# Pairs of squared channel chunks added on GpSimd ahead of a norm's ones-matmuls

## The edit

GpSimd adds the squares of chunks 2q and 2q + 1 in place, and TensorE then sums four chunks in the place of eight. GpSimd's program walks the same list of steps as the other engines; ahead of a norm's adds it issues the weight loads whose buffer is freed by a unit that stands ahead of that norm on TensorE.

```diff
         def ones_sum(key, n):
             b = take(("nrm",) + key, act_ln)
             pe.wait_ge(const_made, "ones")
-            for k in range(8):
-                if k % 2 == 0:
-                    pe.wait_ge(sq_made, key + (k // 2,))
-                ins = t.matmul(b[:, 0:n], lhsT=ones1[:], rhs=sq[:, k, 0:n], start=(k == 0), stop=(k == 7))
+            for q in range(4):
+                pe.wait_ge(paired, key + (q,))
+                ins = t.matmul(b[:, 0:n], lhsT=ones1[:], rhs=sq[:, 2 * q, 0:n], start=(q == 0), stop=(q == 3))
             ins.then_inc(*group.mark(("nrm",) + key))
...
+        def add_pairs(key, n):
+
+            while 4 <= sent[0] < NBLK and group.count(blk_end.get(sent[0] - 4)) < group.count(("nrm",) + key):
+                fetch(sent[0])
+            for q in range(4):
+                pool.wait_ge(sq_made, key + (q,))
+                g.tensor_tensor(out=sq[:, 2 * q, 0:n], in0=sq[:, 2 * q, 0:n], in1=sq[:, 2 * q + 1, 0:n],
+                                op=ALU.add).then_inc(*paired.mark(key + (q,)))
+
+        def norms(steps):
+            for step in steps:
+                if step[0] == "nrm":
+                    add_pairs(step[1:], NS[step[2]])
+                elif step[0] == "kvn":
+                    add_pairs(("kv",), 256)
+
         fetch(3)
         g.dma_start(out=poolw[:], in_=pool_w[:, :]).then_inc(*poolw_in.mark("poolw"))
+        norms(ffn_steps(1))
+        norms(mix_steps())
         fetch(B_AT["xq"][1])
...
         for step in attention_steps():
-            if step[0] == "smp":
+            if step[0] == "nrm":
+                for q in range(4):
+                    key, n = step[1:], NS[step[2]]
+                    pool.wait_ge(sq_made, key + (q,))
+                    g.tensor_tensor(out=sq[:, 2 * q, 0:n], in0=sq[:, 2 * q, 0:n], in1=sq[:, 2 * q + 1, 0:n],
+                                    op=ALU.add).then_inc(*paired.mark(key + (q,)))
+            elif step[0] == "smp":
                 n = step[1]
...
+        norms(ffn_steps(2))
         fetch(NBLK)
```

More of the change, by code:

```diff
@@ L334, in build_program @@
     sq_made = Tally(sem("act_square_done"))
+    paired = Tally(sem("pool_pair_done"))
     act_ln = Tally(sem("act_ln_done"))
@@ L354, in build_program @@
     y_st = Tally(sem("dma_y_out"), 16)
-    tallies = [group, act_out, dve_out, sq_made, act_ln, rstd_made, h_made, act_copy, dve_step, mixed, const_made, kv_made,
+    tallies = [group, act_out, dve_out, sq_made, paired, act_ln, rstd_made, h_made, act_copy, dve_step, mixed, const_made, kv_made,
                init_in, poolw_in, mem_in, st_in, kv_st, st_st, y_st] + w_in + x0_in + x_in + k_in + v_in
```

## The computation

```
def _rms(x, g):
    xf = x.astype(jnp.float32)
    y = xf * lax.rsqrt(jnp.mean(xf * xf, axis=-1, keepdims=True) + EPS)
    return (y * g.astype(jnp.float32)).astype(x.dtype)

x = _swiglu_half(x, g_ffn1, w_ffn1_in, w_ffn1_out)      # _rms, two products, + x
z = _rms(x, g_mix) @ w_mix_in
...                                                     # trailing windows, short convolution
x = x + jnp.concatenate([p, cb * yc], axis=-1) @ w_mix_out
x = _cross_attn(x, g_xq, w_xq, w_xo, mem_k, mem_v)      # _rms(x) @ w_xq; mem_k, mem_v from _rms(mem)
x = _swiglu_half(x, g_ffn2, w_ffn2_in, w_ffn2_out)
y = _rms(x, g_final)
```

## Baseline

| | before |
|---|---|
| median of 3 runs | 1465.15 us |
| profiled execution, its own time | 1466.04 us |
| its span (slowest core; others 1457.2 and up) | 1464.5 us |
| TensorE matmul busy | 1384.6 us, 95% |
| VectorE busy | 573.5 us, 39% |
| ScalarE busy | 375.7 us, 26% |
| GpSimd busy | 43.1 us, 3%, all of it DMA issues |
| ones-matmuls (L393) | 208, 47.7 us busy |
| mean granted TensorE clock of the cores | 0.992 to 0.994 |

### One profiled run, no edit

One profiled execution on the slowest core, in us unless ns is written; L12 is line 12 of the kernel. 1 busy time (PEld: TensorE's weight loads), 2 busy tenths in 40 slices (PEclk: granted clock), 3 DMA queues, 4 the chain that ended last, 5 costly groups with the idle time before them and its releaser, 6 DMA issues.

```text
span 1464.5 us, 21516 instructions; the slowest of 8 cores (1457.2 to 1464.5 us)
## 1 busy us (share of the span) xinstructions
PE 1384.6 (95%) x7948; PEld 737.4 (50%) x7948; DVE 573.5 (39%) x1021; ACT 375.7 (26%) x719; POOL 43.1 (3%) x85
## 2 busy tenths in 40 slices
PE   0799999999999999799999989999999999999996
PEld 0345555555555554445555655555555555555553
DVE  0432532224222256676663235642342224322265
ACT  1633011110111134443334444331101110011132
POOL 0000000000000000000100111000000000000000
PEclk9999999999999999999999999999999999999998
DMA  9611172130721303000725697122122111311024
GB/s 162 223 22 30 30 128 45 30 58 1 133 40 30 58 17 58 16 1 15 123 37 100 117 149 127 29 51 50 30 42 46 29 30 30 58 30 30 0 96 149
DMA packets 25699, 89.74 MB, mean 61 GB/s; under 512 B 3584, under 2 KB 14976, under 8 KB 19584
## 3 DMA queue, kind: packets, MB, share of 16 engines
q0 software_dynamic: 11664, 66.20, 26.2%
q1 hardware_dynamic: 13360, 22.12, 4.6%
q10 hardware_dynamic: 576, 0.07, 0.0%
HBM read 142.97 MB, written 11.60 MB: 106 GB/s over the span
## 4 chain that ended last, share of the span: by engine, by line
PE 85%; DVE 5%; DMA 4%; ACT 2%; issue 2%; DVEq 0%; SPq 0%; ACTq 0%; POOL 0%; POOLq 0%
PE ps L404 79%; DMA xT<-x 3%; PE ps L393 2%; DVE Z L899 2%; DMA Z<-cv 1%; DVE sq L872 1%; DVE hT L774 1%; ACT sq L590 1%; PE ps L499 1%; PE ps L510 1%; DVE xT L774 1%; DVE Z L861 0%; PE ps L422 0%; PE ps L433 0%; PE ps L491 0%
## 5 line engine op out<-in xcount | busy, mean ns | idle before, releaser
L404 PE MATMUL ps<-hT,wsl 128*128 128x440 bf16 (+1 forms) x4800 | 898.2, 348 | 2.4 <-DMA wsl<-wts 1.6
L404 PEld LDWEIGHTS ps<-hT,wsl 128*128 128x128 bf16 x4800 | 469.7, 98 | 417.0 <-issue 10.2
L404 PE MATMUL ps<-U,wsl 128*128 128x440 bf16 (+1 forms) x2080 | 385.6, 347 | 0.0
L837 DVE TENSOR_TENSOR U<-ps,sg 128x440 bf16<-128x440 f32 (+1 forms) x220 | 134.1, 612 | 479.9 <-PE ps L404 477.0
L404 PEld LDWEIGHTS ps<-U,wsl 128*128 128x128 bf16 x2080 | 203.5, 98 | 178.8
L633 ACT ACTIVATE sg<-ps 128x440 f32<-128x440 f32 (+1 forms) x220 | 117.2, 533 | 599.3 <-PE ps L404 595.9
L795 DVE SCALAR_TENSOR_TENSOR xT<-ps,xT 128x440 f32<-128x440 f32 (+1 forms) x240 | 143.6, 610 | 137.1 <-PE ps L404 136.6
L774 DVE SCALAR_TENSOR_TENSOR hT<-xT,gains_sb,rstd 128x440 bf16<-128x440 f32 (+1 forms) x160 | 95.0, 667 | 101.5 <-ACT rstd L607 101.5
L590 ACT ACTIVATE sq<-xT 128x880 bf16<-128x880 f32 (+1 forms) x100 | 88.9, 921 | 127.2 <-DVE xT L795 56.9
L393 PE MATMUL ps<-sq,ones 128*128 128x440 bf16 (+2 forms) x208 | 47.7, 359 | 48.5 <-ACT sq L590 47.9
L994 POOL DMA_DIRECT2D wsl<-wts x48 | 25.5, 532 | 1144.2 <-PE ps L404 1005.3
(11 more groups left out here) (62 smaller groups left out, 317.4 us busy)
## 6 DMA issues: line engine op xcount, KB each, us to landing
wsl<-wts POOLq DMA_DIRECT2D x44, 1024.0 KB, 9.7
Z<-ck POOLq DMA_DIRECT2D x16, 512.0 KB, 6.7
Z<-cv POOLq DMA_DIRECT2D x16, 512.0 KB, 8.7
xT<-x SPq DMA_DIRECT2D x4, 1760.0 KB, 33.4
y<-xT SPq DMA_DIRECT2D x8, 880.0 KB, 3.9
wsl<-wts POOLq DMA_DIRECT2D x4, 768.0 KB, 7.4
xT<-x SPq DMA_DIRECT2D x4, 416.0 KB, 14.6
y<-xT SPq DMA_DIRECT2D x2, 832.0 KB, 3.7
```

The source lines that it names most:

```text
L404: ins = t.matmul(b[:, 0:n], lhsT=wsl[blk % 4][:, k * 512 + col:k * 512 + col + 128], rhs=rhs[:, k, C0[s]:C0[s] + n], start=(k == 0), stop= ...
L837: v.tensor_tensor(out=U[:, jl, c0:c0 + n], in0=bank(key)[:, 0:n], in1=sg[sgs.index.get(key, 0)][:, 0:n], op=ALU.mult).then_inc(*dve_out.ma ...
```

## Expected

It took TensorE, busy 95% of the span, to bound the kernel. Halving gave -13.4 us and waits +12 to 27 us, so -1 to +14 us, middle about +5.5: 1470.5 us, range 1461 to 1481.

## Timing with the edit

Slower: a run takes 2.1% more time than it did.

The changed kernel takes 1496.42 us (median of 4, 1495.37 to 1496.74); the kernel before, on the same chip, 1465.41 us. The ratio is 1.021, 95% interval 1.0198 to 1.0222: 31.0 us slower.

A forecast was written before the change was run, and what follows sets the result against it.

The forecast's parts named there:

- the places that it named: Norms where TensorE was to wait: five first, the memory, the last, two behind weight loads, and some behind cache loads in attention.
- 12 to 27 us: Sum of all added costs: seven norms 5 to 11 us, two behind weight loads 7 to 12, cache loads 0 to 4.
- The add's length: One GpSimd add between each pair of squares and its ones-matmul, bounded by 0.6 to 1.2 us on 440 columns.
- Seven norms whose squares TensorE waits for in any case: Five first norms, the memory norm and the last: one add plus lag each, 0.7 to 1.7 us, together 5 to 11 us.
- 11 for 12 us: Upper end of the cost summed for the seven norms that wait for ScalarE's squares, given as 11 us.
- Two norms behind a weight load: Fourth norms ahead of the mix and of attention: TensorE stands 3.6 to 6 us at each, 7 to 12 us together.
- cache loads up to 4 us: Norms behind cache loads in attention were to add 0 to 4 us.
- 7 to 16 us: Costs behind loads: 7 to 12 us at two norms behind weight loads, 0 to 4 us behind cache loads.
- Halving the ones-matmuls at 18 norms: Where squares are ready long before, four ones-matmuls instead of eight were to save 0.745 us per norm, 13.4 us together.
- a middle of 5.5: Middle of the forecast sum of -1 to +14 us against the kernel before, given as about +5.5 us.

## Afterwards

### Why the prediction was wrong

The prediction said 1470.5 us, slower with a chance of 0.62; the kernel took 1496.4 us, 31 us more than before. The direction was right, and the places that it named do wait; the size was not right. The main cause of the outcome is TensorE's waits for GpSimd's adds, and the slow clock behind them: with the weight and cache loads put behind the adds, and the norms whose squares TensorE waits for anyway done without adds, the kernel took 1459.2 us, 7.8 us less than the kernel before. So the waits that these two edits remove cost 31.0 + 7.8 = 38.8 us, clock included, where 12 to 27 us had been summed.

- The add's length, taken as 0.6 to 1.2 us, was right. On 440 columns four in a row took 3.93 us, 0.98 us each. The Trainium skill (GPSIMD Engine Reference, section 3.1) had led to an estimate of about 1.0 us, and these rows agree. Adds cut to 16 columns (256 ns), with all else left in place, brought the kernel to 1464.3 us, 0.998 times before, so their length is what costs.
- Seven norms whose squares TensorE waits for in any case were to pay one add plus a lag, 0.7 to 1.7 us each, 5 to 11 us together (seven times 1.7 is 12). Too small: with these seven done the old way, without adds, the kernel took 1478.5 us, 18 us less. At three of the first norms the root came 1.6 to 1.7 us later, near the upper bound; then the next units ran late by a further 1.3 to 1.7 us, because the granted clock had fallen to 0.50 (7 matmuls in 2 us, 13 before).
- Two norms behind a weight load were to cost 3.6 to 6 us each, and cache loads up to 4 us. The first was right: TensorE stood from 572.8 to 578.04 us ahead of the mix, but for three matmuls. But the 32 matmuls behind it took 8.74 us instead of 6.11, and two norms in attention waited behind cache loads for four adds each, one of them moving ScalarE by 4.2 us. With the loads put behind the adds the kernel took 1474.6 us, 22 us less, where 7 to 16 us had been counted.
- The missing term is the clock. With matmuls run inside the waits, whose result nobody reads, the waits stayed but the clock kept its upper level; the kernel then took 1487.2 us, 9.2 us less. The forecast read each wait as time in which TensorE stands, and nothing after it.
- Halving the ones-matmuls at 18 norms was to give back 18 x 0.745 = 13.4 us. The size holds for a norm that waits for nothing (the third ahead of the mix and the second and third ahead of attention came 0.72 to 0.75 us earlier each; in the last stage two came 0.5 us earlier), but not the number: four of the 18 turned into waits of 1.4 to 4.0 us and two into short ones of 0.7 and 0.9 us. With the second matmul put back at all norms, the cores that can be compared took 5.9 us more; a single execution stands behind this, so it is a size and not an exact one.
- GpSimd and VectorE slowing each other was no term of the sum. VectorE's scaling slowed from 667 to 718 ns, but it was at 750 ns in the kernel of 1459.2 us, so it is not the main cause; what it costs by itself no run shows.

The step that failed is thus the price of a wait: the bounds were taken from the adds' length, without the clock behind them and with too few places. (Two slips of the working, 11 for 12 us above and a middle of 5.5 for 6.1 us, do not matter here.) The forecast had said that the time would lie between -1 and +14 us of the kernel before.

### What to carry to other kernels

An operation that is moved to an idle engine takes a place in that engine's queue: look at what it issues just ahead, and at what each issue waits for. Here four adds behind a load that waits for TensorE's last unit cost more (4.2 us at the fourth norm ahead of the mix) than the four matmuls they replaced (0.75 us). Turning the order round is not free either: with a load put behind the adds TensorE stood up to 5.3 us for that load's block. A wait of TensorE should be priced with the matmuls behind it at the lower clock; rows of 32 matmuls before and after a wait show whether it fell.

### What the runs showed of the hardware

- A wait need not be empty to bring the clock down. Before, TensorE made two ones-matmuls every 0.83 us at the first norms and the granted clock stayed at 1.00; after, it stood for 1.3 to 1.7 us, then made one every 0.97 us, and at three of these norms the clock fell to 0.50 during the wait or right behind it. With filler matmuls in these waits it stayed at 1.00.
- GpSimd's add and VectorE's scaling slow each other when they overlap. On core 0 of the changed kernel, 18 of the 160 scalings ahead of matmuls overlap an add and took 1.12 us on average, the others 0.67 us; adds of 440 columns took up to 1.52 us, in the middle 1.02 us. VectorE's add of a PSUM bank to `xT`, which has one SBUF input, kept its time: the 47 that overlap an add took 0.60 us, the others 0.61 us. The Trainium skill (SBUF — State Buffer, Who interferes with whom) says that a VectorE instruction with two SBUF inputs contends with a GpSimd instruction that reads SBUF, and one with a single SBUF input, outside the two-port modes, does not; these rows agree.
